# Two first quarters of the activations fetched at the head of two queues, and the first products placed ahead of the other quarters' transposes

## The chip, the cores and the metric

The kernel runs on one core of a Trainium2 chip. The metric is the device time of one execution in microseconds (us). Before the change three runs gave 758.1 to 758.45 us, with a median of 758.45.

## The reference, cut to what matters

Two transformer blocks follow each other on an activation matrix X of 256 tokens by 1024 features, all in float32. The opening, where the change lies, computes a projection of X and then the forget gates and keys:

```
x = setup_inputs()["x"]                    # (1, 256, 1024)
proj = x @ w_in                            # w_in (1024, 3080)
q_a, k_a, v_a, f_a, q_b, k_b, v_b = split(proj)
log_f = log_sigmoid(f_a + b_forget)        # 8 columns, the first product of the kernel
y = concat(forgetting_attention(q_a, k_a, v_a, log_f), chunked_band_attention(q_b, k_b, v_b))
x = layer_norm(ALPHA * x + y @ w_out)
x = layer_norm(ALPHA * x + conv_ffn(x))    # then a retention/MLA layer and a MoBA layer
```

## The kernel before

**The work and its pieces.** Each matrix product runs over pieces of weights, 128 partitions by 1024 columns (512 KB), numbered from 0 in the order of use. To keep float32 accuracy each operand is split into a high and a low part: ScalarE (ACT) writes the high part as a copy in a shorter format (`w_hi`), VectorE (DVE) writes the low part as the difference (`w_lo`), and TensorE (PE) makes three matmuls for each product, high by high, high by low and low by high (`three`, L823 to L825). Weight pieces land in a ring of five buffers (`raw`); the SyncE queue (SP) fetches the next one when DVE has made the low part of an old one.

**X.** X has its tokens on the partitions when it is fetched, but a product needs its features there. So PE transposes it against an identity matrix (L999), four 128 by 128 blocks at a time; ACT copies the four as the high part (`turn`, L1138) and DVE makes the low part (L1296). This goes by quarters of X, 128 tokens by 512 features, 256 KB each. They are called here A0 and B0 (tokens 0 to 127 and 128 to 255 with features 0 to 511) and A1 and B1 (the same tokens with features 512 to 1023). Their semaphores are `x_in0` (A0), `x_in2` (B0), `x_in1` (A1) and `x_in3` (B1).

**The first products.** Piece 0 holds the weights of the forget gates. It has two halves with 12 matmuls each: the step `("mm", 0, 0)`, called F1 here, needs the first column half of piece 0 (called W0a) and quarters A0 and B0; the step `("mm", 0, 1)`, called F2, needs the other half of piece 0 (W0b) and all four quarters. W0a and W0b have semaphores of their own, and each is split by one ACT and one DVE instruction of half width: W0a by L1243 and L1571, W0b by L1246 and L1575. Before the transposes and between them PE runs dummy products (`warm`, L1046) on a block of ones.

**The order.** `plan()` writes one list of steps, ORDER. Each engine goes through that list and runs its own part of every step, in that order: a step that stands earlier in the list comes earlier on every engine that it uses, and an engine that waits for a step holds everything behind it. In the opening the list begins with the dummies, the split of W0a, the transposes of A0, B0, A1 and B1 with the split of W0b behind B0, and then the products of piece 0, which `run("f", 0)` emits. The fetches of `("load", "start")` stand on SP; W0a alone is issued by ACT, ahead of its first step (L1239).

Of the kernel before, what the change touches and what calls it, by code (L numbers as in the profile page):

```python
# [25 lines left out]
P = 128  # L26
S = 256
NT = S // P
# [206 lines left out]
for h in range(8):  # L235
    u = "0" if h < 4 else f"1{h // 2 - 2}"
# [17 lines left out]
def plan():  # L254
# [4 lines left out]
    def emit(step, *gives):  # L259
        order.append(step)  # L260
        given.update(gives)

    def background():

        if pending and pending[0][0] <= given:
            _, steps, gives = pending.pop(0)
            for st in steps:
                emit(st)
            given.update(gives)

    def require(names):
        while not names <= given:
            if not pending[0][0] <= given:
                given.update(name for name, _ in turning)
                turning.clear()
            need, steps, gives = pending.pop(0)
            assert need <= given, (names - given, need - given)
            for st in steps:
                emit(st)
            given.update(gives)  # L280

    def split_to(u, parts=("hi", "lo")):


        for part in parts:
            while state[part] < min(u, NU):
                emit((f"split_{part}", state[part]))
                state[part] += 1

    def evacuate(c):  # L290
        emit(("evac", c))
        if CH[c]["evac"][0] in ("rope", "mla_q"):
            turning.append([CH[c]["name"], TURN_WAIT])
        else:
            given.add(CH[c]["name"])

    def run(name, rate, needs=lambda i: set(), early=0, between=(), tail=(), inside={}):

        c = BY[name]
        ch = CH[c]
        n = ch["n"]
        late = LATE.get(name, 0)
        halves = [(i, part) for part in (0, 1) for i in range(early)]
        halves += [(i, part) for i in range(early, n - late) for part in (0, 1)]
        halves += [(i, 0) for i in range(n - late, n) if late] + [(i, 1, nn) for nn in (0, 1) for i in range(n - late, n) if late]
        split_to(ch["u0"] + early)  # L310
        for x, half in enumerate(halves):
            i, part = half[:2]
            u = ch["u0"] + i
            require(needs(i))
            for st in inside.get(half, ()):
                emit(st)
            if between and half in ((early - 1, 0), (0, 1)):
                emit(between[half[1]])
            emit(("mm", ch["u0"] + i) + half[1:])
            if late and i == n - 1 and part == 0:  # L320
                emit(("norm_first", ch["evac"][1]))
            if late and half == (n - 1, 1, 0):
                for part_ in ("norm_mean", "norm_scale"):
                    for q in range(2):
                        emit((part_, ch["evac"][1], 0, q))
                emit(("norm_half", ch["evac"][1]))
            if late and i >= n - late:
                to = ch["u0"] + n - late + RING + (name != "out3") * 4
                split_to(min(u + AHEAD + 2 if part == 0 else NU, to), ("hi",))
                split_to(min(u + AHEAD + 1 if part == 0 else NU, to), ("lo",))  # L330
            elif i < early:
                if part == 1:
                    split_to(u + AHEAD + 1)
            elif part == 0 or late:
                split_to(u + AHEAD + 1, ("hi",))
                split_to(u + AHEAD, ("lo",))
            else:
                split_to(u + AHEAD + 1)
            for t in turning:
                t[1] -= 1  # L340
            while turning and turning[0][1] <= 0:
                given.add(turning.pop(0)[0])
            state["credit"] += rate
            while state["credit"] >= 1:
                background()
                state["credit"] -= 1
            if x == len(halves) - 1 - (2 if late else 0):
                for st in tail:
                    emit(st)
            if x == len(halves) - 1:  # L350
                evacuate(c)
# [35 lines left out]
    def turn_x(base, t):  # L387

        return [("turn", new_t(("x", t, q), ("X", t, q), True, 2 * t + q, base)) for q in range(2)]
# [10 lines left out]
    emit(("load", "start"))  # L400
    tok0, tok1 = turn_x(0, 0), turn_x(0, 1)
    emit(("warm", 0))
    emit(("split_hi", 0, 0))
    emit(("split_lo", 0, 0))
    for i, st in enumerate((tok0[0], tok1[0], tok0[1], tok1[1])):
        emit(st)
        if i < 3:
            emit(("warm", i + 1))
        if i == 1:
            split_to(1)  # L410

    for name in ("f", "kA0", "qA0", "vA", "kA1", "kB0"):
        run(name, 0, inside={(1, 1): [("forgotten",)]} if name == "kA0" else {})
# [167 lines left out]
def build(nc, t):  # L581
    with ExitStack() as ctx:
        def sb(name, shape, dt=F32):
            return ctx.enter_context(nc.sbuf_tensor(name, shape, dt))

        def sem(name):
            return ctx.enter_context(nc.semaphore(name))

        raw = sb("raw", [P, RAW, PIECE])
# [5 lines left out]
        res = sb("res", [P, NT, D])  # L595
# [68 lines left out]
        landed = [sem(f"landed{i}") for i in range(RAW)]  # L664
# [7 lines left out]
        half_landed, half_hi, half_lo = sem("half_landed"), sem("half_hi"), sem("half_lo")  # L672
        x_in = [sem(f"x_in{i}") for i in range(2 * NT)]
# [104 lines left out]
        @block.sync  # L778
        def _(sp):
            def load_piece(u):  # L780
                n = piece_size(u)
                if u >= RAW:
                    sp.wait_ge(lo_done, u - RAW + 1)
                sp.dma_start(raw[:, u % RAW, 0:n], t["w"][u, :, 0:n]).then_inc(landed[u % RAW], 16)

            for step in ORDER:
                if step == ("load", "start"):
                    sp.dma_start(ident, t["const"][:, 0:P]).then_inc(ident_in, 16)
                    for tt, q in ((0, 0), (1, 0), (0, 1), (1, 1)):
                        if (tt, q) == (0, 1):  # L790
                            sp.dma_start(raw[:, 0, 512:1024], t["w"][0, :, 512:1024]).then_inc(landed[0], 16)
                        sp.dma_start(res[:, tt, q * 512:(q + 1) * 512],
                                     t["x"][0, tt * P:(tt + 1) * P, q * 512:(q + 1) * 512]).then_inc(x_in[2 * tt + q], 16)
                    for u in range(1, RAW):
                        load_piece(u)
                elif step[0] == "split_lo":
                    if len(step) == 2 and step[1] + RAW < NU:
                        load_piece(step[1] + RAW)
                    if step[1] == CH[BY["down"]]["u0"] - 24:
                        sp.wait_ge(y_lo, 8)  # L800
                        sp.dma_start(posi, t["positions_2"].partition_broadcast(P)).then_inc(pos_in, 16)
                    if step == ("split_lo", 0):
                        sp.dma_start(cst[:, P:], t["const"][:, P:]).then_inc(const_in, 16)
                        sp.dma_start(bforget, t["b_forget"]).then_inc(bf_in, 16)
                    elif step[1] == 4:
                        sp.dma_start(bias[:, :, :], t["bias"]).then_inc(bias_in, 16)
                    elif step[1] == 12:
                        sp.dma_start(cvp[:], t["conv"]).then_inc(conv_in, 16)
                        sp.dma_start(decay[:], t["decay"]).then_inc(even_in, 16)
                elif step == ("store",):  # L810
                    for i in range(2 * NT):
                        tt, q = divmod(i, 2)
                        sp.wait_ge(x_ready, 2 * NT * 3 + i + 1)
                        sp.dma_start(t["out"][0, tt * P:(tt + 1) * P, q * 512:(q + 1) * 512],
                                     res[:, tt, q * 512:(q + 1) * 512]).then_inc(stored, 16)
            sp.wait_ge(stored, 16 * 2 * NT)
# [3 lines left out]
        def _(pe):  # L820
# [220 lines left out]
            def warm(n):  # L1041

                if n == 0:
                    pe.wait_ge(half_ready, 1)
                for _ in range((4, 1, 1, 1)[n]):
                    nc.tensor.matmul(acc[:, 3, 0:256], fox[:, 3, 0:P], fox[:, 3, :], start=True, stop=True)  # L1046

            for step in ORDER:
# [63 lines left out]
        def _(act):  # L1112
# [123 lines left out]
                act.wait_ge(h_done, j + 1)  # L1236
                nc.scalar.activation(S_hi[:, j, :], hh[j % 2], ACT.Copy).then_inc(h_hi, 1)

            act.dma_start(raw[:, 0, 0:512], t["w"][0, :, 0:512]).then_inc(half_landed, 16)  # L1239
            for step in ORDER:  # L1240
                if step == ("split_hi", 0, 0):
                    act.wait_ge(half_landed, 16)
# [484 lines left out]
```

## Time and profile before

| | |
|---|---|
| median of three runs | 758.45 us |
| the profiled execution's own time | 758.4 us |
| its span, first to last instruction | 756.6 us |
| outside the span | 1.8 us |
| PE busy | 744.5 us, 98% |
| DVE busy | 544.3 us, 72% |
| ACT busy | 395.3 us, 52% |
| moved by DMA | 131.62 MB, mean 174 GB/s |

A busy share is an average over the whole program. The opening of about 12 us has other limits than the rest: there PE has little to do, and the question at each point is which of its operands comes last.

### The profile page before, as it was taken

The page shows a single profiled execution, that of the slowest core. Times are in us where ns is not written, and L with a number is a line of the kernel's source. Part 1 is how long each engine was busy: PE and PEld are TensorE (multiplying, and loading weights), DVE is VectorE, ACT ScalarE, POOL GpSimd, SP SyncE. Part 2 cuts the span into 40 slices and gives each one's busy share as a digit, 9 for nine tenths or more (in the row PEclk, how much of TensorE's full clock was granted, in tenths as well). Part 3 has the DMA queues.
Part 4 walks back from the last instruction along what each step waited for, and adds up shares of the span by engine and source line. Part 5 has one row for each costly group of instructions (what it writes and reads, how often), then busy time and mean ns, then how long its engine had stood idle before and what let it go on. Part 6 is the DMA issues. An engine that isn't in the chain of part 4 may idle for free.

```text
span 756.6 us, 12055 instructions
## 1 busy us (share of the span) xinstructions
PE 744.5 (98%) x4486; PEld 639.9 (85%) x4486; DVE 544.3 (72%) x961; ACT 395.3 (52%) x649; POOL 41.6 (5%) x53
## 2 busy tenths in 40 slices
PE   8999999999999999999999999999999999999995
PEld 7997877888888888799899778987788879988974
DVE  4576678699999855858586566956574686977766
ACT  5656671787777654266445534433443334565460
POOL 0000001021111200100000000000000010000001
PEclk9999999999999999999999999999999999999998
DMA  8863354456555596075345334553486617436402
GB/s 322 324 240 112 112 196 139 167 195 207 191 194 169 174 333 200 17 278 195 123 144 189 119 109 140 193 186 123 165 281 194 221 59 236 137 128 196 162 5 83
DMA packets 37897, 131.62 MB, mean 174 GB/s; under 512 B 4360, under 2 KB 4752, under 8 KB 37712
## 3 DMA queue, kind: packets, MB, share of 16 engines
q1 hardware_dynamic: 36144, 125.09, 49.1%
q0 software_dynamic: 1552, 5.51, 2.3%
q8 instruction: 36, 0.59, 0.3%
q10 hardware_dynamic: 144, 0.26, 0.1%
q14 instruction: 21, 0.17, 0.1%
HBM read 129.79 MB, written 1.06 MB: 173 GB/s over the span
## 4 chain that ended last, share of the span: by engine, by line
PE 96%; DVE 2%; DMA 1%; issue 0%; SPq 0%; DVEq 0%
PE acc L823 24%; PE acc L825 23%; PE acc L824 23%; PE acc L873 10%; PE acc L874 5%; PE acc L944 2%; PE acc L960 2%; PE acc L980 2%; PE acc L999 1%; PE acc L942 1%; PE acc L1012 1%; DMA res<-in_x 1%; PE acc L950 1%; PE acc L973 0%; PE acc L1023 0%; PE acc L1036 0%
## 5 line engine op out<-in xcount | busy, mean ns | idle before, releaser
L1289 DVE TENSOR_TENSOR w_lo<-raw,w_hi 128x1024 fp32r<-128x1024 f32 (+1 forms) x223 | 262.1, 1197 | 74.4 <-ACT w_hi L1118 73.6
L1118 ACT ACTIVATE w_hi<-raw 128x1024 fp32r<-128x1024 f32 (+1 forms) x223 | 225.8, 1033 | 83.3 <-PE acc L825 73.9
L823 PE MATMUL acc<-X,w_hi 128*128 128x256 f32 x528 | 152.3, 288 | 0.1
L825 PE MATMUL acc<-X,w_lo 128*128 128x256 f32 x528 | 149.3, 283 | 0.0
L824 PE MATMUL acc<-X,w_hi 128*128 128x256 f32 x528 | 149.3, 283 | 0.0
L873 PE MATMUL acc<-X,w_hi 128*128 128x512 f32 x320 | 111.2, 392 | 0.0
L823 PEld LDWEIGHTS acc<-X,w_hi 128*128 128x128 f32 x528 | 101.0, 191 | 5.7 <-issue 5.3
L823 PE MATMUL acc<-w_hi,S_hi 128*128 128x512 f32 x256 | 101.8, 398 | 0.0
L824 PEld LDWEIGHTS acc<-X,w_hi 128*128 128x128 f32 x528 | 101.1, 192 | 0.4 <-issue 0.2
L825 PEld LDWEIGHTS acc<-X,w_lo 128*128 128x128 f32 x528 | 101.1, 191 | 0.0
L824 PE MATMUL acc<-w_lo,S_hi 128*128 128x512 f32 x256 | 99.9, 390 | 0.0
L825 PE MATMUL acc<-w_hi,S_lo 128*128 128x512 f32 x256 | 99.8, 390 | 0.0
L874 PE MATMUL acc<-X,w_lo 128*128 128x256 f32 x320 | 89.6, 280 | 0.0
L823 PE MATMUL acc<-w_hi,X 128*128 128x512 f32 (+1 forms) x192 | 74.3, 387 | 0.0
L825 PE MATMUL acc<-w_hi,X 128*128 128x512 f32 (+1 forms) x192 | 71.6, 373 | 0.0
L824 PE MATMUL acc<-w_lo,X 128*128 128x512 f32 (+1 forms) x192 | 71.5, 373 | 0.0
L873 PEld LDWEIGHTS acc<-X,w_hi 128*128 128x128 f32 x320 | 59.9, 187 | 13.2
L874 PEld LDWEIGHTS acc<-X,w_lo 128*128 128x128 f32 x320 | 60.5, 189 | 0.0
L823 PEld LDWEIGHTS acc<-w_hi,S_hi 128*128 128x128 f32 x256 | 48.1, 188 | 12.0 <-issue 2.1
L825 PEld LDWEIGHTS acc<-w_hi,S_lo 128*128 128x128 f32 x256 | 48.1, 188 | 10.1
L824 PEld LDWEIGHTS acc<-w_lo,S_hi 128*128 128x128 f32 x256 | 48.1, 188 | 9.6 <-issue 0.2
L823 PEld LDWEIGHTS acc<-w_hi,X 128*128 128x128 f32 x192 | 36.2, 189 | 8.4 <-issue 2.8
(181 smaller groups left out, 957.1 us busy)
## 6 DMA issues: line engine op xcount, KB each, us to landing
raw<-in_w SPq DMA_DIRECT2D x225, 512.0 KB, 4.1
raw<-in_w SPq DMA_DIRECT2D x11, 256.0 KB, 2.8
gate<-in_ln_gain POOLq DMA_DIRECT2D x4, 512.0 KB, 4.2
gate<-in_ln_bias POOLq DMA_DIRECT2D x4, 512.0 KB, 5.9
res<-in_x SPq DMA_DIRECT2D x4, 256.0 KB, 5.0
gate<-in_bias SPq DMA_DIRECT2D x1, 1024.0 KB, 7.3
out<-res SPq DMA_DIRECT2D x4, 256.0 KB, 2.1
rot<-cum POOLq DMA_DIRECT2D x1, 512.0 KB, 8.1
```

The source lines that it names most:

```text
L823: nc.tensor.matmul(out, a_hi, b_hi, start=start, stop=False)
L824: nc.tensor.matmul(out, a_hi, b_lo, start=False, stop=False)
L825: return nc.tensor.matmul(out, a_lo, b_hi, start=False, stop=stop)
L873: nc.tensor.matmul(acc[:, b0 + i, :], wh[:, w], X[:, k, :, :], start=k == 0, stop=False)
L874: last = nc.tensor.matmul(acc[:, b0 + i, 0:S], wl[:, w], X_hi[:, k, :], start=False, stop=k == KT - 1)
L942: nc.tensor.matmul(dst, qT[s][:, h, q], kT[s][:, h, 0:nk], start=True, stop=False)
L944: last[i] = nc.tensor.matmul(dst, qT[s][rows, h // 2, q], kT[s][rows, h // 2, 0:nk], start=True, stop=True)
L950: last[i] = nc.tensor.matmul(dst, qpeT[rows, h // 2, q], kpeT[rows, 0, 0:nk], start=False, stop=True)
L960: last = nc.tensor.transpose(job[:, 2 + j % 2, b * P:(b + 1) * P], pr[:, j % 2, b * P:(b + 1) * P], ident)
L980: last = nc.tensor.matmul(job[i * HD:(i + 1) * HD, 3, q0:q0 + n], vv[s][:, tt, v], ptb[:, (j + i) % 2, b0:b0 + n], start=tt == 0, stop=tt ...
L1118: nc.scalar.activation(home(u, "hi")[:, 0:n], raw[:, u % RAW, 0:n], ACT.Copy).then_inc(hi_done, 1)
L1289: nc.vector.tensor_tensor(home(u, "lo")[:, 0:n], raw[:, u % RAW, 0:n], home(u, "hi")[:, 0:n].bitcast(F32), ALU.subtract).then_inc(lo_done, 1)
```

## The change

Three things are moved, and one dummy is dropped.

1. Fetches. ACT issues B0 instead of W0a. SP issues the identity, A0, W0a, W0b, A1, B1 and then the pieces; before it issued the identity, A0, B0, W0b, A1, B1 and the pieces.
2. Splits of piece 0. The steps of W0a and W0b stand behind the transposes of A0 and B0; before, W0a stood ahead of A0 and W0b behind B0.
3. Products. F1 is emitted ahead of the transposes of A1 and B1, and `run` leaves it out later; before, it came behind all four.
4. The fourth dummy step (one product of 256 columns) goes.

```diff
@@ run
-            emit(("mm", ch["u0"] + i) + half[1:])
+            if ("mm", u, part) != ("mm", 0, 0):
+                emit(("mm", u) + half[1:])
@@ plan
     emit(("load", "start"))
     tok0, tok1 = turn_x(0, 0), turn_x(0, 1)
     emit(("warm", 0))
+    emit(tok0[0])
+    emit(("warm", 1))
+    emit(tok1[0])
+    emit(("warm", 2))
     emit(("split_hi", 0, 0))
     emit(("split_lo", 0, 0))
-    for i, st in enumerate((tok0[0], tok1[0], tok0[1], tok1[1])):
-        emit(st)
-        if i < 3:
-            emit(("warm", i + 1))
-        if i == 1:
-            split_to(1)
+    split_to(1)
+    emit(("mm", 0, 0))
+    emit(tok0[1])
+    emit(tok1[1])
@@ SP
-                    for tt, q in ((0, 0), (1, 0), (0, 1), (1, 1)):
-                        if (tt, q) == (0, 1):
-                            sp.dma_start(raw[:, 0, 512:1024], t["w"][0, :, 512:1024]).then_inc(landed[0], 16)
-                        sp.dma_start(res[:, tt, q * 512:(q + 1) * 512],
-                                     t["x"][0, tt * P:(tt + 1) * P, q * 512:(q + 1) * 512]).then_inc(x_in[2 * tt + q], 16)
+                    sp.dma_start(res[:, 0, 0:512], t["x"][0, 0:P, 0:512]).then_inc(x_in[0], 16)
+                    sp.dma_start(raw[:, 0, 0:512], t["w"][0, :, 0:512]).then_inc(half_landed, 16)
+                    sp.dma_start(raw[:, 0, 512:1024], t["w"][0, :, 512:1024]).then_inc(landed[0], 16)
+                    for tt in range(NT):
+                        sp.dma_start(res[:, tt, 512:1024], t["x"][0, tt * P:(tt + 1) * P, 512:1024]).then_inc(x_in[2 * tt + 1], 16)
@@ PE
-                for _ in range((4, 1, 1, 1)[n]):
+                for _ in range((4, 1, 1)[n]):
@@ ACT
-            act.dma_start(raw[:, 0, 0:512], t["w"][0, :, 0:512]).then_inc(half_landed, 16)
+            act.dma_start(res[:, 1, 0:512], t["x"][0, P:S, 0:512]).then_inc(x_in[2], 16)
```

The changed program has three more lines above its engines' code, so L999 of before is L1002 after, L1046 is L1049, L823 to L825 are L826 to L828, L1138 is L1141, L1243 and L1246 are L1246 and L1249, L1296 is L1299, and L1571 and L1575 are L1574 and L1578.

On PE, from the transposes of B0 (`x_in2`) on, this stands in a row before:

```order
L999 MATMUL acc<-cst,res 128x128 [waits ident_in,x_in2]
L999 MATMUL acc<-cst,res 128x128 x3
L1046 MATMUL acc<-rtmp 128x256
L999 MATMUL acc<-cst,res 128x128 [waits ident_in,x_in1]
L999 MATMUL acc<-cst,res 128x128 x3
L1046 MATMUL acc<-rtmp 128x256
L999 MATMUL acc<-cst,res 128x128 [waits ident_in,x_in3]
L999 MATMUL acc<-cst,res 128x128 x3
L823 MATMUL acc<-X,w_hi 128x256 [waits t_lo,half_lo]
```

All four quarters are transposed before the first matmul of F1, which is the row that waits for `t_lo` and `half_lo`. In the changed program F1 follows the transposes of B0 and one dummy:

```order
L1002 MATMUL acc<-cst,res 128x128 [waits ident_in,x_in2]
L1002 MATMUL acc<-cst,res 128x128 x3
L1049 MATMUL acc<-rtmp 128x256
L826 MATMUL acc<-X,w_hi 128x256 [waits t_lo,half_lo]
L827 MATMUL acc<-X,w_hi 128x256
```

and behind the last of its 12 matmuls stand the transposes of A1 (`x_in1`) and B1 (`x_in3`) and then the first matmul of F2:

```order
L828 MATMUL acc<-X,w_lo 128x256
L1002 MATMUL acc<-cst,res 128x128 [waits ident_in,x_in1]
L1002 MATMUL acc<-cst,res 128x128 x3
L1002 MATMUL acc<-cst,res 128x128 [waits ident_in,x_in3]
L1002 MATMUL acc<-cst,res 128x128 x3
L826 MATMUL acc<-X,w_hi 128x256 [waits t_lo,lo_done]
```

The transposes of A1 and B1 have moved from ahead of F1 to between F1 and F2. On ACT, from the split of W0a (`half_landed`) to that of piece 1 (`landed1`), this stands before:

```order
L1243 ACTIVATE w_hi<-raw 128x512 [waits half_landed]
L1138 ACTIVATE X<-acc 128x4x128 [waits t_ready] x2
L1246 ACTIVATE w_hi<-raw 128x512 [waits landed0]
L1138 ACTIVATE X<-acc 128x4x128 [waits t_ready] x2
L1118 ACTIVATE w_hi<-raw 128x1024 [waits landed1]
```

and this in the changed program:

```order
L1141 ACTIVATE X<-acc 128x4x128 [waits t_ready] x2
L1246 ACTIVATE w_hi<-raw 128x512 [waits half_landed]
L1249 ACTIVATE w_hi<-raw 128x512 [waits landed0]
L1141 ACTIVATE X<-acc 128x4x128 [waits t_ready] x2
L1121 ACTIVATE w_hi<-raw 128x1024 [waits landed1]
```

The split of W0a has moved behind the copies of A0 and B0. DVE has the same order as ACT, before and after.

## Rows read from the trace of the kernel before

**Rows 1.** The page, section 4: the chain that ended last, by engine.

```profile
PE 96%; DVE 2%; DMA 1%; issue 0%; SPq 0%; DVEq 0%
```

**Rows 2.** Busy time by stretch, from 12 us on.

```profile
core 0: us, PE busy (x) PEld busy (x) DVE busy (x) ACT busy (x) POOL busy (x), PEclk, DMA share, GB/s
12.00:747.60 735.60, 734.44 (x4442) 632.04 (x4440) 533.55 (x945) 389.15 (x641) 40.01 (x46) 1.00 0.52 173
747.60:751.00 3.40, 0.00 (x1) 0.00 (x0) 3.26 (x6) 0.00 (x0) 0.00 (x0) 1.00 0.41 154
751.20:756.60 5.40, 0.00 (x0) 0.00 (x0) 2.88 (x5) 0.00 (x0) 0.99 (x1) 0.50 0.26 97
```

**Rows 3.** The chain in order of time, its only transfer: start, length, what.

```profile
2.59 5.81 DMA res<-in_x
```

**Rows 4.** PE in order of time: start, us, instructions, idle before.

```profile
1.10 3.78 PE L1046 MATMUL acc<-rtmp 128*128 128x256 f32 x8 [1.10 <-POOL rtmp L1619]
...
5.18 1.12 PE L999 MATMUL acc<-cst,res 128*128 128x128 f32 x4 [0.29 <-DMA res<-in_x]
6.09 1.05 PE L1046 MATMUL acc<-rtmp 128*128 128x256 f32 x2
6.94 0.63 PE L999 MATMUL acc<-cst,res 128*128 128x128 f32 x4
7.41 0.60 PE L1046 MATMUL acc<-rtmp 128*128 128x256 f32 x2
8.44 0.66 PE L999 MATMUL acc<-cst,res 128*128 128x128 f32 x4 [0.44 <-DMA res<-in_x]
...
9.37 0.60 PE L999 MATMUL acc<-cst,res 128*128 128x128 f32 x4
9.73 0.36 PE L823 MATMUL acc<-X,w_hi 128*128 128x256 f32 x1
...
11.12 0.28 PE L825 MATMUL acc<-X,w_lo 128*128 128x256 f32 x1
11.48 0.36 PE L823 MATMUL acc<-X,w_hi 128*128 128x256 f32 x1
```

**Rows 5.** ACT in order of time.

```profile
4.51 0.63 ACT L1243 ACTIVATE w_hi<-raw 128x512 fp32r<-128x512 f32 x1 [2.06 <-DMA raw<-in_w]
...
7.61 0.60 ACT L1138 ACTIVATE X<-acc 128x512 fp32r<-128x512 f32 x1 [0.68 <-PE acc L999]
8.10 0.62 ACT L1246 ACTIVATE w_hi<-raw 128x512 fp32r<-128x512 f32 x1
...
10.01 0.60 ACT L1138 ACTIVATE X<-acc 128x512 fp32r<-128x512 f32 x1 [0.27 <-PE acc L999]
10.51 2.21 ACT L1118 ACTIVATE w_hi<-raw 128x1024 fp32r<-128x1024 f32 x2
```

**Rows 6.** DVE in order of time.

```profile
5.17 0.69 DVE L1571 TENSOR_TENSOR w_lo<-raw,w_hi 128x512 fp32r<-128x512 f32 x1 [5.17 <-ACT w_hi L1243]
...
8.24 0.69 DVE L1296 TENSOR_TENSOR X<-acc,X 128x512 fp32r<-128x512 f32 x1 [0.58 <-ACT X L1138]
8.85 0.68 DVE L1575 TENSOR_TENSOR w_lo<-raw,w_hi 128x512 fp32r<-128x512 f32 x1
...
10.64 0.69 DVE L1296 TENSOR_TENSOR X<-acc,X 128x512 fp32r<-128x512 f32 x1 [0.18 <-ACT X L1138]
11.58 4.96 DVE L1289 TENSOR_TENSOR w_lo<-raw,w_hi 128x1024 fp32r<-128x1024 f32 x4 [0.25 <-ACT w_hi L1118]
```

**Rows 7.** Fetches of the identity and B0: issue, then us to landing.

```profile
0.74 0.38 SPq L788 DMA_DIRECT2D cst<-in_const  x1
1.65 0.42 SPq L792 DMA_DIRECT2D res<-in_x  x1
```

```profile
cst<-in_const SPq DMA_DIRECT2D x1, 64.0 KB, 3.5
res<-in_x SPq DMA_DIRECT2D x1, 256.0 KB, 4.1
```

## The prediction

> **What bounds the kernel now.** I read the chain that ended last first, since the change touches only the first 12 us of 757 and the question is whether anything behind them could take up a shift. The chain is 96% PE, and its DMA share is 1% [rows 1]: in order of time that is one transfer, the fetch of A1, 5.81 us up to 8.40 [rows 3]. Behind it no transfer stands on the chain. The busy times by stretch say the same: from 12.00 to 747.60 us PE is busy for 734.44 of 735.60 us [rows 2]. From 12 us on the kernel is a full PE, so a microsecond won or lost before that is won or lost at the end, but for at most 735.60 - 734.44 = 1.16 us of PE idle time.
>
> Then I read the opening engine by engine, in order of time. What the reader is to see is what F2 waits for, because F2 is where PE begins to run without a break: it starts at 11.48 [rows 4]. Its last operand is the low part of B1, which DVE finishes at 10.64 + 0.69 = 11.33 [rows 6]; ACT copied B1 from 10.01 to 10.61 [rows 5], behind its transposes of 9.37 to 9.97 [rows 4]. So the chain into F2 is transposes of B1, copy on ACT, difference on DVE, F2. F1's 12 matmuls from 9.73 on [rows 4] lie inside that chain: they run on PE while ACT and DVE work on A1 and B1. They cost nothing now, and they are the cover of those two engines' work.
>
> **What the change does to that chain.** After it F1 stands ahead of the transposes of A1 and B1, on an engine that takes matmuls in order. That it does so is seen in the rows of before: F1's operands were there at 8.24 + 0.69 = 8.93 (B0) and 5.17 + 0.69 = 5.86 (W0a) [rows 6], yet it began at 9.73, directly behind B1's transposes [rows 4]. So I go through the new order step by step, with durations of the same instructions.
>
> Up to B0 nothing moves on PE. A0's transposes start at 5.18, when A0 has landed [rows 4]; A0 stays second in SP's queue, and beside it ACT's queue carries 256 KB as before (B0 for W0a). B0's transposes run at 6.94 behind the dummies, and they did not wait for their data: the row has no wait, and B0 was there at 1.65 + 4.1 = 5.8 [rows 4, 7]. So fetching B0 earlier, at about 4.5 as W0a was [rows 5], gives nothing. W0a takes B0's old place in SP's queue and lands at about 5.8; it is needed at 8.1.
>
> The copy of B0 on ACT stays at 7.61 [rows 5]. Behind it now comes the split of W0a, which before was done at 4.51 in idle time: it takes the place at 8.10 that W0b has in the rows, and ends at 8.10 + 0.63 = 8.73. DVE follows at 8.85, as it did for W0b, and ends at 8.85 + 0.69 = 9.54 [rows 6]. PE starts 11.48 - 11.33 = 0.15 after DVE's end [rows 4, 6], so F1 starts at 9.69. It starts only 0.04 earlier than the 9.73 of before: its new place is paid for by the late split of W0a.
>
> From F1's start to the slot behind its last matmul are 1.39 us (9.73 to 11.12) and one more matmul's 0.12, the mean step of those 11 [rows 4]: 1.51. So A1's transposes start at 9.69 + 1.51 = 11.20. One quarter's transposes hold the next instruction for 6.94 to 7.41 = 0.47 and end after 0.60 [rows 4]: A1 is ready at 11.80, B1 starts at 11.67 and is ready at 12.27. Their data were there by 9.37 at the latest, when B1's transposes ran before [rows 4]. ACT starts 0.04 after PE (9.97 to 10.01): A1's copy runs 11.84 to 12.44; B1's may start 0.49 behind A1's start (7.61 to 8.10), at 12.33, and ends at 12.93 [rows 5]. DVE starts 0.03 after ACT (10.61 to 10.64), at 12.47 for A1, and needs 0.61 from start to start (8.24 to 8.85): B1's difference runs 13.08 to 13.77 [rows 6]. F2 starts 0.15 later, at 13.92.
>
> Against 11.48 that is 2.44 us later. The dropped dummy is in this sum: it stood between A1 and B1 and gives back nothing, since PE now idles there anyway. PE is idle from 8.01 to 9.69 and from about 12.1 to 13.92; what hid ACT's and DVE's work on A1 and B1 was F1, and behind B1 there is nothing ready for PE to do.
>
> **What is late next.** Piece 1's split is queued on ACT behind B1's copy, before at 10.51, now at 12.82, and its low part on DVE at 13.9 instead of 11.58 [rows 5, 6]: 2.3 later, ready at about 15.1, while F2's 12 matmuls last until 13.92 + 1.5 = 15.4. So piece 1 adds no wait. SP's fetches behind the first five pieces wait for DVE's low parts and move by the same 2.3 or less; no transfer stands on the chain behind 8.40 [rows 3], and PE's need moves as far. So the 2.4 us go through to the end.
>
> The profiled execution took 758.4 us, 1.8 more than its span, and is 0.05 below the median of the runs shown. 758.4 + 2.4 = 760.8 us.
>
> **Bounds.** Two costs are not in the trace. One is PE's clock after the two new idle stretches of 1.7 and 1.8 us. At the kernel's end the granted clock still reads 1.00 in the 3.40 us after the last matmul, and 0.50, the lower of the levels 1.2 and 2.4 GHz, from 751.20 on [rows 2]; so the lower bound is nothing, since each new stretch is about half of what was borne there. The upper bound is a fall: in the opening the dummies come at half rate (two in 1.05 us at 6.09, two in 0.60 at 7.41), and PE needed from 1.10 to about 6.9 to get there [rows 4]. Another 5.8 us at half rate would lose 2.9. I take nothing, because it is nearer to the row of 3.40 us. The other is A0's landing: it could be earlier by what the identity allows, which lands at 0.74 + 3.5 = 4.2 [rows 7], 0.9 before 5.18. I take no change, since the same number of bytes stands ahead of A0 and beside it.
>
> **The rivals.** The clock falls in the idle stretches: 760.8 + 2.9 = 763.7. For it speaks that PE is busy for less than half of 8.0 to 13.9; against it the 3.40 us at 1.00. The Trainium skill ("TensorE: Matmul & The Clock Gate", section "HAM oscillation — how this bites in real kernels") says that waits for data between bursts of matmuls bring the clock back down, so that each burst begins slowly; by that rule it would be these 763.7 us and not 760.8. The trace agrees in that the clock fell at the end, and no run here shows it for two short waits. Chance 0.12.
>
> Not slower: PE takes A1's and B1's transposes while F1 waits. Then A1 runs at 8.44 as before and B1 at 9.37 at the latest. DVE would do A0, B0, W0a, W0b, A1, B1 in that order, 0.61 apart from 8.24 on: B1 at 10.68, F2 at 11.52, so no change, 758.4. It decides from the point where F1 may be passed; F1's wait for its turn from 8.93 to 9.73 speaks against it. Chance 0.05.
>
> The delay is taken up later: PE's whole idle time from 12 to 747.6, 1.16 us [rows 2], would have to be waits for things that don't move with PE. That gives 760.8 - 1.2 = 759.6; the chain without transfers [rows 1, 3] speaks against it. Chance 0.08.
>
> A0 lands earlier, since B0 no longer follows it on its queue: at best the 0.9 us of the identity, and the whole chain from A0 to F2 moves with it: 2.44 - 0.9 = 1.5, or 759.9. Chance 0.05.
>
> **How the numbers follow.** The forecast has 0.70, with a range of its own of 760.2 to 761.4 (half a microsecond for steps of some 0.05 each). A measurement of this kernel can tell about 0.2%, 1.5 us, from no change: slower means above 760.0. That is the forecast and the clock, 0.82; the other three are within it, 0.18, of which I give 0.02 to a gain by something that the rows do not show. The range goes from 759.6, which takes in the two partial cases, to 762.3, half of the price of the clock; out of it are the not-slower case and the worse half of the clock, about 0.11.
>
> **What would show it.** F1's first matmul at about 9.7 with a wait for DVE's W0a; the eight transposes in one row at about 11.2; copies of A1 and B1 on ACT at 11.8 and 12.3; F2 at about 13.9, with some 1.8 us idle before it that DVE's difference of B1 ends; the same PE idle time behind that; a granted clock of 1.00 from 14 us on and F2's matmuls 0.12 apart. The prediction is wrong if A1's transposes stand ahead of 11 us, if F2's matmuls come 0.2 apart, or if the chain behind 14 us holds a transfer.

## The result: 1.9 us slower, and the profile after

The changed kernel takes 760.14 us (median of 13 runs, 759.37 to 761.16) against 758.26 us for the kernel before in the same rounds (13 runs, 757.42 to 760.27). The ratio is 1.0024 with a 95% interval of 1.0016 to 1.0031: 1.88 us slower, with 1.2 to 2.4 us inside the interval. That is inside the predicted range and 0.66 us below the predicted 760.8.

The page of the changed kernel, its head and its chain by engine:

```profile
span 758.7 us, 12051 instructions
PE 744.2 (98%) x4484; PEld 639.8 (84%) x4484; DVE 543.9 (72%) x961; ACT 394.7 (52%) x649; POOL 41.6 (5%) x53
PE 97%; DVE 2%; issue 0%; DVEq 0%; ACT 0%; POOL 0%; POOLq 0%
```

PE does 0.3 us less (the dropped dummy) and the span is 2.1 us longer. In this profile the chain holds no transfer, where before it held one, the fetch of A1 [rows 1, 3]. In a second profile of the changed kernel it begins with the fetch of A0, 4.18 us up to 5.36, which is the 1% of DMA here:

```profile
PE 96%; DVE 2%; DMA 1%; issue 0%; DVEq 0%; ACT 0%; SPq 0%
```

In neither does a fetch stand on the chain behind A0's transposes: what PE waits for there is ACT's and DVE's work. PE in order of time, first profile:

```profile
4.68 1.08 PE L1002 MATMUL acc<-cst,res 128*128 128x128 f32 x4
5.55 1.06 PE L1049 MATMUL acc<-rtmp 128*128 128x256 f32 x2
6.41 0.89 PE L1002 MATMUL acc<-cst,res 128*128 128x128 f32 x4
7.13 0.60 PE L1049 MATMUL acc<-rtmp 128*128 128x256 f32 x2
9.30 0.38 PE L826 MATMUL acc<-X,w_hi 128*128 128x256 f32 x1 [1.57 <-DVE w_lo L1574]
...
10.71 0.28 PE L828 MATMUL acc<-X,w_lo 128*128 128x256 f32 x1
10.83 1.04 PE L1002 MATMUL acc<-cst,res 128*128 128x128 f32 x8
13.53 0.35 PE L826 MATMUL acc<-X,w_hi 128*128 128x256 f32 x1 [1.66 <-DVE X L1299]
13.73 0.28 PE L827 MATMUL acc<-X,w_hi 128*128 128x256 f32 x1
13.84 0.28 PE L828 MATMUL acc<-X,w_lo 128*128 128x256 f32 x1
```

These answer to [rows 4]. F1 starts at 9.30 after 1.57 us of idle PE, which DVE's low part of W0a ends. All eight transposes of A1 and B1 stand behind it, and F2 starts at 13.53 after 1.66 us more, which DVE's difference of B1 ends. ACT and DVE, against [rows 5, 6]:

```profile
7.33 0.60 ACT L1141 ACTIVATE X<-acc 128x512 fp32r<-128x512 f32 x1 [0.94 <-PE acc L1002]
7.83 0.62 ACT L1246 ACTIVATE w_hi<-raw 128x512 fp32r<-128x512 f32 x1
8.35 0.62 ACT L1249 ACTIVATE w_hi<-raw 128x512 fp32r<-128x512 f32 x1
11.47 1.09 ACT L1141 ACTIVATE X<-acc 128x512 fp32r<-128x512 f32 x2 [2.50 <-PE acc L1002]
12.44 2.95 ACT L1121 ACTIVATE w_hi<-raw 128x1024 fp32r<-128x1024 f32 x3
```

```profile
7.96 0.69 DVE L1299 TENSOR_TENSOR X<-acc,X 128x512 fp32r<-128x512 f32 x1 [0.84 <-ACT X L1141]
8.57 0.68 DVE L1574 TENSOR_TENSOR w_lo<-raw,w_hi 128x512 fp32r<-128x512 f32 x1
...
12.10 1.29 DVE L1299 TENSOR_TENSOR X<-acc,X 128x512 fp32r<-128x512 f32 x2 [2.25 <-ACT X L1141]
13.53 2.36 DVE L1292 TENSOR_TENSOR w_lo<-raw,w_hi 128x1024 fp32r<-128x1024 f32 x2
```

Where the time went can be read off ACT: it idles for 2.50 us up to 11.47, and DVE for 2.25 up to 12.10, both for A1's transposes, which wait behind F1. Then PE idles for them. The work is the same as before; it now runs one engine after the other instead of side by side.

Behind F2 nothing has changed. Busy time by stretch, for the stretch that answers to 12.00 to 747.60 in [rows 2]:

```profile
core 0: us, PE busy (x) PEld busy (x) DVE busy (x) ACT busy (x) POOL busy (x), PEclk, DMA share, GB/s
14.00:749.70 735.70, 734.50 (x4443) 632.11 (x4441) 533.32 (x945) 388.65 (x641) 40.03 (x46) 1.00 0.52 172
```

PE is idle for 1.20 us there, 1.16 before. From F2's start to the last instruction both kernels take the same time, 756.60 - 11.48 = 745.12 us before and 758.67 - 13.53 = 745.14 after. So the whole question is when F2 starts.

### The profile page after: what moved, and what is told of

The parts are those of the page before. It is cut to its first block, busy times and chain, and to the rows that moved or that the text cites. A ratio compares the mean times of both kernels' runs of the same rounds, so it can differ in the third digit from the quotient of the medians.

```text
span 758.7 us, 12051 instructions
## 1 busy us (share of the span) xinstructions
PE 744.2 (98%) x4484; PEld 639.8 (84%) x4484; DVE 543.9 (72%) x961; ACT 394.7 (52%) x649; POOL 41.6 (5%) x53
## 3 DMA queue, kind: packets, MB, share of 16 engines
HBM read 129.79 MB, written 1.06 MB: 172 GB/s over the span
## 4 chain that ended last, share of the span: by engine, by line
PE 97%; DVE 2%; issue 0%; DVEq 0%; ACT 0%; POOL 0%; POOLq 0%
PE acc L826 24%; PE acc L828 23%; PE acc L827 23%; PE acc L876 10%; PE acc L877 5%; PE acc L947 2%; PE acc L963 2%; PE acc L983 2%; PE acc L1002 1%; PE acc L945 1%; PE acc L1015 1%; PE acc L1049 1%; PE acc L953 1%; PE acc L976 0%; PE acc L1026 0%; PE acc L1039 0%
## 5 line engine op out<-in xcount | busy, mean ns | idle before, releaser
L826 PE MATMUL acc<-X,w_hi 128*128 128x256 f32 x528 | 152.3, 288 | 3.2 <-DVE X L1299 1.7
L828 PE MATMUL acc<-X,w_lo 128*128 128x256 f32 x528 | 149.3, 283 | 0.0
L826 PEld LDWEIGHTS acc<-X,w_hi 128*128 128x128 f32 x528 | 101.0, 191 | 9.3 <-issue 7.0
L826 PE MATMUL acc<-w_hi,S_hi 128*128 128x512 f32 x256 | 101.8, 398 | 0.0
L828 PEld LDWEIGHTS acc<-X,w_lo 128*128 128x128 f32 x528 | 101.1, 192 | 0.0
L828 PE MATMUL acc<-w_hi,S_lo 128*128 128x512 f32 x256 | 99.8, 390 | 0.0
L826 PE MATMUL acc<-w_hi,X 128*128 128x512 f32 (+1 forms) x192 | 74.3, 387 | 0.0
L828 PE MATMUL acc<-w_hi,X 128*128 128x512 f32 (+1 forms) x192 | 71.6, 373 | 0.0
L826 PEld LDWEIGHTS acc<-w_hi,S_hi 128*128 128x128 f32 x256 | 48.1, 188 | 11.9 <-issue 2.1
L828 PEld LDWEIGHTS acc<-w_hi,S_lo 128*128 128x128 f32 x256 | 48.1, 188 | 10.2
L826 PEld LDWEIGHTS acc<-w_hi,X 128*128 128x128 f32 x192 | 36.2, 189 | 8.3 <-issue 2.8
```

Source lines behind the costliest of these rows:

```text
L826: nc.tensor.matmul(out, a_hi, b_hi, start=start, stop=False)
L828: return nc.tensor.matmul(out, a_lo, b_hi, start=False, stop=stop)
```

## The experiments

The order theory, the prediction's, says that the loss comes from F1 standing on PE ahead of the transposes of A1 and B1, with the later split of W0a adding to it only because F1 leads. The rivals were that the fetches cost it (W0a lands later), that the late split costs it by itself, and that the idle stretches cost it through PE's clock. Every change below is in the opening alone. Each time is the median of 11 or 12 runs beside the kernel before in the same rounds.

**The fetches alone.** The kernel before, with the changed fetches on SP and ACT (ACT's line is shown, SP's list is that of the change):

```diff
-            act.dma_start(raw[:, 0, 0:512], t["w"][0, :, 0:512]).then_inc(half_landed, 16)
+            act.dma_start(res[:, 1, 0:512], t["x"][0, P:S, 0:512]).then_inc(x_in[2], 16)
...
```

> Kernel before with the changed fetches alone (ACT issues B0, SP issues W0a in its place). Order theory (the cost is F1 standing ahead of the transposes of A1 and B1): no change, 758.3 us within 0.4; W0a lands at about 6, its split holds A0's copy on ACT by at most 0.5 us, B0's copy stays where it was, F2 starts between 11.0 and 11.5. Fetch theory (the cost is W0a arriving later on SP's queue): most of the 1.9 us, 760 us, F2 at 13 or later.

Measured 758.03 us against 758.23, ratio 0.9997 (0.9988 to 1.0006): no change that can be told. F2 starts at 11.18. The fetches alone are not the loss. They may give a little: A1 lands at 7.93 us in this profile and at 7.35 to 8.00 in the others with these fetches, against 7.95 to 8.40 in the five with the fetches of before that issue A1 at the same place. No run shows that gain in the time.

**F1 put back.** The changed kernel, with F1 behind all four transposes:

```diff
     split_to(1)
-    emit(("mm", 0, 0))
     emit(tok0[1])
     emit(tok1[1])
```

> Changed kernel with F1 put back behind the transposes of A1 and B1, all else as changed (fetches, late splits of W0a and W0b, no fourth dummy). Order theory: the loss is gone, 758.3 us within 0.4; ACT copies A1 behind the two splits, F2 at 11.1 to 11.5. Late-split theory (the cost is that W0a is split behind B0's copy): the loss stays, 760 us.

Measured 757.96 us against 758.23, ratio 0.9999 (0.9990 to 1.0008): the loss is gone, with the fetches and the late splits still in. PE of this run:

```profile
7.60 1.32 PE L1000 MATMUL acc<-cst,res 128*128 128x128 f32 x8 [0.54 <-DMA res<-in_x]
8.68 0.36 PE L824 MATMUL acc<-X,w_hi 128*128 128x256 f32 x1
...
10.54 0.36 PE L824 MATMUL acc<-X,w_hi 128*128 128x256 f32 x1 [0.18 <-DVE X L1297]
```

A1's and B1's transposes run when their data have landed (7.56 and 8.22), F1 fills 8.68 to 10.19, and PE idles for 0.18 us ahead of F2 instead of 1.66. So the late split by itself is not the cause either. In this profile F2 starts at 10.54, some 0.8 us earlier than in any profile of the kernel before, but the medians differ by only 0.27 us, which is within their interval; the profiled execution (757.52 us) was one of the fastest of its kernel.

**F1 alone moved.** The kernel before, with its fetches and its early split of W0a, and only F1 put ahead (without the fourth dummy; these lines stand in place of the loop over the four transposes, and `run` leaves F1 out later as in the change):

```diff
+    emit(tok0[0])
+    emit(("warm", 1))
+    emit(tok1[0])
+    emit(("warm", 2))
+    split_to(1)
+    emit(("mm", 0, 0))
+    emit(tok0[1])
+    emit(tok1[1])
```

> Kernel before with F1 alone moved ahead of the transposes of A1 and B1 (and the fourth dummy dropped); fetches and early split of W0a as before. Order theory: F1 starts at about 9.1 (0.15 behind B0's difference at 8.93) or up to 0.4 earlier, A1 and B1 are transposed behind its 1.5 us, F2 at about 13.3 less the same 0.4: 1.4 to 1.8 us slower, 759.7 to 760.1. Fetch and late-split theories: no loss, 758.3.

Measured 759.64 us against 758.23, ratio 1.0019 (1.0010 to 1.0028), 1.41 us slower:

```profile
5.23 0.66 PE L1002 MATMUL acc<-cst,res 128*128 128x128 f32 x4 [0.65 <-DMA res<-in_x]
...
8.26 0.36 PE L826 MATMUL acc<-X,w_hi 128*128 128x256 f32 x1 [1.07 <-DVE X L1299]
...
9.77 1.03 PE L1002 MATMUL acc<-cst,res 128*128 128x128 f32 x8
12.47 0.35 PE L826 MATMUL acc<-X,w_hi 128*128 128x256 f32 x1 [1.66 <-DVE X L1299]
```

F1 waits here for DVE's B0 and not for W0a, and the same 1.66 us of idle PE stand ahead of F2. Both start earlier than was expected (8.7 to 9.1 and 12.9 to 13.3), since A0's four transposes took 0.66 us here and not the 1.12 of [rows 4]: the clock was high from A0 on. One edit brings back three quarters of the loss.

What is left is 1.88 - 1.41 = 0.47 us. This is a difference of two measured losses whose intervals are 1.1 and 1.4 us wide, so by itself it is known only roughly. The traces show it better. In two profiles with the clock high from A0 on it is 8.26 - 5.23 = 3.03 us from A0's transposes to F1 here, and 8.94 - 5.40 = 3.54 in the changed kernel (its second profile, further below). The 0.51 between them is the late split of W0a ahead of F1: one DVE step of 0.61, 8.85 instead of 8.24 [rows 6], less 0.1, since PE starts 0.15 behind DVE's B0 and 0.05 behind its W0a.

**Half of it.** As the last one, but A1's transposes stay ahead of F1 and only B1's come behind:

```diff
     split_to(1)
+    emit(tok0[1])
     emit(("mm", 0, 0))
-    emit(tok0[1])
     emit(tok1[1])
```

> As the run before it, but A1's transposes stay ahead of F1 and only B1's stand behind it. Order theory: one quarter's copy and difference instead of two in the chain behind F1 (0.6 us less) and one quarter's transposes less (0.45): F2 at about 12.3 to 12.7, 0.8 to 1.2 us slower, 759.1 to 759.5. If the idle stretches themselves cost something (the clock), the loss would fall by more than the two terms, since PE idles for less: under 0.5 us.

Measured 759.31 us against 758.23, ratio 1.0014 (1.0005 to 1.0023), 1.08 us slower:

```profile
5.37 1.11 PE L1002 MATMUL acc<-cst,res 128*128 128x128 f32 x4 [0.49 <-DMA res<-in_x]
...
7.99 0.66 PE L1002 MATMUL acc<-cst,res 128*128 128x128 f32 x4
9.10 0.36 PE L826 MATMUL acc<-X,w_hi 128*128 128x256 f32 x1 [0.46 <-DVE X L1299]
...
10.61 0.60 PE L1002 MATMUL acc<-cst,res 128*128 128x128 f32 x4
12.71 0.36 PE L826 MATMUL acc<-X,w_hi 128*128 128x256 f32 x1 [1.50 <-DVE X L1299]
```

From F1 to F2 it is 3.61 us, against 12.47 - 8.26 = 4.21 with both quarters behind: 0.60 less. The expectation had two terms, 0.6 and 0.45, and the second was wrong: with two quarters, B1's transposes and copy already run beside A1's, so that leaving one out saves a single DVE step. Between the medians only 0.33 us of that 0.60 shows, with intervals too wide to tell the two apart. F1 is not later here for standing behind A1's transposes: its row has 0.46 us of wait for DVE's difference of B0, because A0's transposes ran at the low clock (1.11 us). At the high clock A1's transposes at 7.99 would still have held it until about 8.5, against 8.26 with both quarters behind; this is an estimate from the 0.47 us that four transposes hold the next instruction [rows 4]. One quarter behind F1 thus costs most of what two do: the chain of transposes, copy and difference is paid as soon as anything stands behind F1.

**The idle stretches filled.** The changed kernel, with dummies where PE idles:

```diff
+    emit(("warm", 3))
     emit(("mm", 0, 0))
     emit(tok0[1])
     emit(tok1[1])
+    emit(("warm", 4))
...
-                for _ in range((4, 1, 1)[n]):
+                for _ in range((4, 1, 1, 2, 3)[n]):
```

> Changed kernel with its two idle stretches on PE filled: two more dummies ahead of F1 and three behind the transposes of B1. Order theory: 760.1 us as the changed kernel (within 0.4), F2 still released by DVE's difference of B1. Clock rival (idle PE costs speed): faster than the changed kernel by 0.7 us or more.

Measured 760.22 us against 757.98, ratio 1.0028 (1.0018 to 1.0039): as slow as the changed kernel.

```profile
6.97 1.46 PE L1051 MATMUL acc<-rtmp 128*128 128x256 f32 x6
9.14 0.39 PE L828 MATMUL acc<-X,w_hi 128*128 128x256 f32 x1 [0.71 <-DVE w_lo L1576]
...
11.55 1.46 PE L1051 MATMUL acc<-rtmp 128*128 128x256 f32 x6
13.38 0.36 PE L828 MATMUL acc<-X,w_hi 128*128 128x256 f32 x1 [0.37 <-DVE X L1301]
```

PE is now idle for 0.71 and 0.37 us instead of 1.57 and 1.66, and F2 still waits for the same difference. The idle stretches are a sign of the loss and not its cause.

**Second and third profiles of both kernels.** In the changed kernel's first profile A0 landed at 4.60 us, against 5.13 before, and I wanted to know whether the fetches did that. Both kernels were run again as they are, twice each.

> Kernel before, unchanged, for a second profile. If A0's landing at 4.6 us in the changed kernel's profile came from the fetches, this one shows 5.0 to 5.3 again and F2 at 11.2 to 11.5; if landings vary between executions of one kernel, it may show anything from 4.6 to 5.3. In either case 745.0 to 745.2 us from F2 to the last instruction.

> Changed kernel, unchanged, for a second profile. If landings vary between executions, A0 lands at 5.0 to 5.3 as in the two kernels with the same fetches; F1 at 9.0 to 9.7, F2 4.2 behind F1, 745.0 to 745.2 us from F2 to the last instruction.

> Kernel before, unchanged, for a third profile. If F2 in this kernel is set by B1's landing and not by the clock of the opening: F2 at 2.2 to 2.4 behind B1's landing whether the transposes of A0 run at the low or at the high clock; 745.1 us behind it, unless the stretch from 131 to 311 us is slow again.

> Changed kernel, unchanged, for a third profile. If F1 in this kernel is set by A0's landing and the clock of the opening: F1 3.5 to 3.6 behind A0's landing with A0's and B0's transposes at the high clock and 4.4 to 4.7 with them at the low one; F2 4.2 behind F1 in either case.

A0 landed at 5.12 and 4.84 in the kernel before, and at 5.36 and 4.57 in the changed one: landings vary from one execution to the next, by more than the two kernels differ. F2 started at 11.48, 11.32 and 11.30 in the three profiles before and at 13.53, 13.18 and 13.21 in the three after. The means are 11.37 and 13.31, 1.94 us apart, close to the measured 1.88. From F2 to the last instruction it is 745.12 to 745.16 us in five of the six profiles; the second one of the kernel before, with 746.9 us, missed what was expected (see the last section). A profile of each in which the opening's clock was high from A0 on, first of the kernel before, then of the changed one:

```profile
5.17 0.66 PE L999 MATMUL acc<-cst,res 128*128 128x128 f32 x4 [0.34 <-DMA res<-in_x]
...
8.29 0.66 PE L999 MATMUL acc<-cst,res 128*128 128x128 f32 x4 [1.16 <-DMA res<-in_x]
8.78 0.60 PE L1046 MATMUL acc<-rtmp 128*128 128x256 f32 x2
9.22 0.60 PE L999 MATMUL acc<-cst,res 128*128 128x128 f32 x4
...
11.32 0.35 PE L823 MATMUL acc<-X,w_hi 128*128 128x256 f32 x1
```

```profile
5.40 0.66 PE L1002 MATMUL acc<-cst,res 128*128 128x128 f32 x4 [0.73 <-DMA res<-in_x]
...
6.33 0.60 PE L1002 MATMUL acc<-cst,res 128*128 128x128 f32 x4
...
8.94 0.39 PE L826 MATMUL acc<-X,w_hi 128*128 128x256 f32 x1 [1.58 <-DVE w_lo L1574]
...
13.18 0.35 PE L826 MATMUL acc<-X,w_hi 128*128 128x256 f32 x1 [1.67 <-DVE X L1299]
```

Four transposes take 0.66 us here, and took 1.12 at the low clock [rows 4]. In the changed kernel that brings F1 from 9.30 to 8.94, although A0 landed 0.76 us later. In the kernel before it brings nothing: F2 follows A1's landing (8.40, 8.25 and 8.22) by 3.08, 3.07 and 3.08 us, whatever the clock did. The expectation took B1's landing for it. B1 landed at 9.07, 8.93 and 8.90, some 0.3 us before its transposes started; these have no wait in the rows and stand directly behind A1's and the fourth dummy step, and the only transfer on the chain is A1's [rows 3]. So the dummy that the change drops may have cost the kernel before up to 0.3 us; every run with F1 moved or put back leaves it out too, and none drops it alone.

**Two tries at a faster order.** In the first, the kernel before fetches and splits W0b behind B1, without the fourth dummy (the call of `split_to` stood behind `tok1[0]`, and SP now issues A0, B0, A1, B1 and then W0b):

```diff
     emit(tok0[1])
     emit(tok1[1])
+    split_to(1)
```

> Kernel before with F1 behind all transposes, the fourth dummy dropped, and W0b fetched and split behind B1 instead of ahead of A1. Order theory: the chain into F2 is one of landings and of ACT's and DVE's work on B1 and W0b; B1 lands at about 8.4 instead of 9.07, B1's difference ends at 10.4 and W0b's at about 11.0, F2 at 10.6 to 11.1 instead of 11.2 to 11.5: 0.3 to 0.6 us faster, 757.7 to 758.0, at the edge of what can be measured. If it is W0b's place that counts, no gain.

Measured 757.73 us against 757.98, ratio 0.9994 (0.9984 to 1.0004): not to be told from no change. In the profiled execution (759.43 us, one of two such among 12) the clock was low up to about 9 us, and F2 waited for the last split and started at 12.47, where 10.6 to 11.1 was expected:

```profile
8.11 1.06 PE L1046 MATMUL acc<-rtmp 128*128 128x256 f32 x2
8.96 1.33 PE L999 MATMUL acc<-cst,res 128*128 128x128 f32 x8
...
12.47 0.38 PE L823 MATMUL acc<-X,w_hi 128*128 128x256 f32 x1 [0.74 <-DVE w_lo L1575]
```

In the second, the kernel with F1 put back does F2's eight matmuls on X's high part first, which need only ACT's copies, and then the four of `wh` by `lo`. (F2 multiplies features 512 to 1023, so of the quarters it reads A1 and B1 alone; that it needs all four, as the section on the kernel says, holds only for the count that it waits for.)

```diff
+                    if step == ("mm", 0, 1):
+                        pe.wait_ge(t_hi, 2 * NT)
+                        for k in range(4, KT):
+                            w = slice(k * P, (k + 1) * P)
+                            nc.tensor.matmul(acc[:, b0, 0:S], wh[:, w], hi[:, k, :], start=False, stop=False)
+                            nc.tensor.matmul(acc[:, b0, 0:S], wl[:, w], hi[:, k, :], start=False, stop=False)
                     wait_operand(step, ch, [("X", tt, part) for tt in range(NT)])
...
+                            last = nc.tensor.matmul(acc[:, b0, 0:S], wh[:, w], lo[:, k, :], start=False, stop=k == KT - 1)
...
```

> Changed kernel with F1 put back behind all transposes, and F2's matmuls reordered: the eight that use X's high part first, which wait only for ACT's copy of B1, then the four that use its low part. If F2's start alone counts: 0.35 us less than with F1 put back alone, since F2 can follow F1 at once. Order theory, with piece 1 as the next bound: nothing to gain, 758.0 within 0.3, because piece 1's low part (ACT 1.06, then DVE 1.23, queued behind B1) ends when F2 now ends; PE then waits ahead of piece 1's first product instead of ahead of F2.

Measured 757.81 us against 758.49, ratio 0.9991 (0.9982 to 1.0000): at most at the edge of a gain.

```profile
9.31 0.38 PE L824 MATMUL acc<-X,w_hi 128*128 128x256 f32 x1
...
10.85 0.28 PE L869 MATMUL acc<-X,w_hi 128*128 128x256 f32 x1
...
12.28 0.34 PE L824 MATMUL acc<-X,w_hi 128*128 128x256 f32 x1
```

PE now runs from F1 through F2 (10.85) into piece 1 (12.28) without a wait, and the gain over F1 put back alone (757.96 against 758.23) cannot be told from nothing. Neither version beats the kernel before by more than these runs can tell.

## Why the prediction was right, and where its size was off

**The cause.** Right, and shown by experiments. F1 ahead of the transposes makes most of the loss by itself (1.41 of 1.88 us), putting it back removes all of it, and the fetches alone change nothing that can be told. The rest, some 0.5 us, is the late split of W0a, which counts only because F1 leads.

**F1 as the cover.** Right. The prediction said that F1 had been hiding ACT's and DVE's work on A1 and B1, and that nothing ready would stand behind B1. The profile has 1.66 us of idle PE there, where 1.8 was forecast (counted from about 12.1; by the sum's own 12.27 for the end of B1's transposes it would have been 1.65).

**F1 gains little by its new place.** Right in kind, too small in size. It was forecast at 9.69, 0.04 us earlier than before, and started at 9.30, 8.94 and 8.98 in the three profiles, against 9.73, 9.57 and 9.54 in those of the kernel before: it gains half a microsecond.

**From F1 to F2.** Right to the hundredth: 13.92 - 9.69 = 4.23 us forecast; 4.23, 4.24 and 4.23 measured. All terms of that part (1.51, 0.47, the copies and differences, 0.15) held.

**The mis-sized term: F1's start.** The sum of 2.44 us was 0.56 too large in time, and the failing step is "Up to B0 nothing moves on PE", with A0's transposes at 5.18 and B0's at 6.94 taken over as fixed. They are not fixed: A0 lands anywhere from 4.57 to 5.36 in the three profiles of the changed kernel, and the clock of the opening rises before A0, between A0 and B0, or during B0. In the kernel before this is hidden, since F2 there hangs on A1's landing; in the changed kernel F2 hangs on F1, and F1 on A0's landing and the clock. The one profile that the sum was worked out from had a late A0 (5.13) together with a low clock up to about 6.9, and no profile of the changed kernel has both.

In the first profile F1 came 0.39 us early. B0's copy on ACT began at 7.33 instead of 7.61 [rows 5], which is 0.28 of it. Another 0.10 is PE's start: 0.05 us behind DVE's W0a (9.25 to 9.30) where the sum had 0.15, which is what it takes behind DVE's differences of X (13.39 to 13.53). Over the three profiles F1 starts at 9.07, 0.62 early, while F2 of the kernel before averages 11.37, 0.11 below the 11.48 of the sum: 2.44 - 0.62 + 0.11 = 1.93, against 1.94 between the profiles. That A0's landing and the clock account for all of F1's early start but that 0.10 was not isolated by an experiment; the six profiles agree with it.

**Nothing behind F2 takes it up.** Right: 745.12 us before, 745.14 after.

**The rivals.** The clock did not fall: F2's matmuls are some 0.12 us apart from 13.73 on and filling the stretches gave nothing. The section of the Trainium skill that the prediction drew on ("TensorE: Matmul & The Clock Gate", section "HAM oscillation — how this bites in real kernels") tells of a kernel whose waits for data are longer than the matmul bursts between them, and longer than the two waits here; it does not state that short ones bring the clock down, so the prediction put more into it than it says. The trace shows no fall behind the waits of 1.57 and 1.66 us. That PE passes a waiting matmul is excluded: in the first profile it idled 1.57 us ahead of F1 up to 9.30, although A1 had landed at 7.48 and B1 at 8.12, and their transposes stood behind F1 in all three profiles. A0's earlier landing was seen, but as a variation between executions.

## What to carry to other kernels

Before a product is moved ahead because its operands are there early, ask what it covers where it stands now. An engine that takes its work in order pays for a move twice: with the wait of the moved step, and with everything that the steps now behind it were feeding on other engines. Here the early product was free where it stood, because it ran while two other engines prepared the last operand; the thing to start first is the longest chain, not the work that is ready first.

In a program whose rest is bound by one full engine, the opening can be judged by one number, the time at which that engine begins to run without a break. When one profile sets the size, ask which of its times vary between executions, and whether the changed chain hangs on another of them than the old one.

## What the runs showed of the hardware that I had not expected

The clock of TensorE rises at different times in executions of one kernel. The granted clock of the rows by stretch reads 1.00 for the whole opening all the same, so there the level has to be read from the time that the instructions take. In the opening two dummies take 1.06 us at the low level and 0.60 at the high one; the change between them came before A0's transposes at 5.17 in one profile of the kernel before and behind the dummies at 6.09 in another [rows 4], and only during the transposes at 8.96 in the slowest opening seen.

One execution of the kernel before took 760.02 us although its F2 started at 11.32. The 1.8 us went in the stretch from 131 to 311 us, without a single wait of PE: one kind of matmul ran slower throughout, 399 ns against 392 in the mean. The group in that profile, and in the third profile of the same kernel (758.23 us):

```profile
L873 PE MATMUL acc<-X,w_hi 128*128 128x512 f32 x320 | 113.2, 399 | 0.0
```

```profile
L873 PE MATMUL acc<-X,w_hi 128*128 128x512 f32 x320 | 111.2, 392 | 0.0
```

What slowed it stays open. It is about the size of the whole change, so a single time of each kernel would not have told the two apart.
